# Row tile 0's values projected ahead of the queries, decode attention one slot later, another order of the first loads

## The chip, the cores and the metric

The kernel runs on the 8 cores of one Trainium2 chip. Every core runs the same program on its own inputs, without talking to the others. The metric is the device time in microseconds of the slowest core; a run is over when the last core is done.

## The reference, cut to what matters

One layer of a streaming encoder. A prompt of 2048 rows and 32 new rows of a running stream (the decode rows, 4096 past rows in a cache) go through the same weights.

```python
h = rmsnorm(x, norm_mix_pre)                       # x: (2048, 1024) and (32, 1024)
rq, rk, rv, rg, dq, dk, dv = split(h @ w_in)       # seven blocks of 512 columns
# retention: rope(rq), rope(rk), chunks of 64, a recurrent state per head
# differential attention: rope(dq), rope(dk); keys up to the end of the row's chunk
a = softmax(q1 k1^T) - lam * softmax(q2 k2^T)
o = rms_normalize(a @ v) * subln_w * (1 - lambda_init)
mix = concat(ret_out, diff_out) @ w_out
x = x + rmsnorm(mix, norm_mix_post)
x = x + rmsnorm(square(relu(rmsnorm(x) @ w_up)) @ w_down, norm_ffn_post)
# results: y, k and v of both streams, the retention states of both
```

## The kernel before, in words

Each core owns 256 of the 2048 rows (two row tiles of 128, called own tiles, 14 and 15 in `visit_tile`) and four decode rows, but projects keys and values of all rows itself, so that no core waits for another. The whole is three matmul phases: the projections with attention woven in (to about 550 us), the output projection, and the MLP. Every fp32 product is made of three reduced products of rounded halves: `x_hi w_hi`, `x_hi w_lo`, `x_lo w_hi`. ScalarE (ACT) rounds the high halves (`rows_high`, `split_hi`), VectorE (DVE) subtracts to get the low halves (`rows_low`, `split_lo`).

The first phase is a sequence of 70 slots, `Schedule.proj`. A slot projects one row tile (1024 inputs, 8 steps `k` of 128) by one weight block of 512 columns: 24 matmuls of 128x512. The blocks are DKB, DVB, DQ (keys, values, queries of the differential attention) and RK, RV, RQ, RG. Slot n of before is: 0 (own tile a, DKB), 1 (own tile z, DKB), 2 (tile 0, DKB), 3 (a, DVB), 4 (z, DVB), 5 (a, DQ), 6 (z, DQ), 7 (tile 0, DVB), and from slot 8 on keys and values of the other tiles in turn. All engines walk over the same slots (`for s in range(NU)`), each with its own program order inside a slot, written out by hand, and wait for one another by semaphores.

What matters around the change:

- A row tile's inputs `x_raw` sit in one of three buffers, and a new tile is loaded (`load_x`) once the last projection of the tile before it in that buffer is done. The buffer of visit v is `v % 3`.
- The 32 decode rows are projected on the side, in fp32, straight from the raw weights (`dec_pieces`, L1231): the pieces [0, 1] and [2, 3] of a block of weights, each behind a given step k of a given slot (`dec_at`). A weight block comes in four pieces of 512 KB, and `split_lo` of a piece waits until the decode rows have used it (`s_dp`), as the low half overwrites the raw one.
- Keys and queries are rotated: DVE forms two terms (`terms`, L959 and L966), GpSimd (POOL) adds them (`rotate`, L687), TensorE turns the result at the end of the next slot (`after`, L1283).
- Each row's norm factor needs the tile once more in row layout (`x_rows`): `row_mean` on ACT (L748) and `power` on POOL.
- Decode attention over the cache starts in slot `DEC0`, two slots behind the evacuation of the decode queries, and takes three slots per block of 512 past rows, for 8 blocks and the new rows. `DEC_END` is its last block's slot (31). Prompt attention begins in slot 32 (`ATT`).
- All loads and stores are issued by SyncE (SP), one queue in the order of its program.

Of the kernel before, what the change touches and what calls it, by code (L numbers as in the profile page):

```python
# [12 lines left out]
P = 128  # L13
# [49 lines left out]
class Schedule:  # L63
# [4 lines left out]
    def __init__(self):  # L68
# [9 lines left out]
        order = [(a, DKB), (z, DKB), (0, DKB), (a, DVB), (z, DVB), (a, DQ), (z, DQ), (0, DVB)]  # L78
# [47 lines left out]
        self.dec_evac = {b: slot + 1 for b, slot in self.dec_slot.items()} | {DKB: 4, DVB: 4}  # L126

# [42 lines left out]
def build_program():  # L170
# [14 lines left out]
    xd_d = given("xd", (P, KT * DEC))  # L185
# [4 lines left out]
    gains_d = given("gains", (P, 4 * KT))  # L190
    rope_d = given("rope", (TILES, P, 288))
    tabs_d = given("tabs", (P, TILES * HEADS + 2 * HEADS + TILES + KEY_BLOCKS + 1))
    decay_d = given("decay", (P, N + DEC))
    ident_d = given("ident", (P, P))
# [19 lines left out]
    ident = keep("ident", [P, P])  # L214
    half = keep("minus_half", [P, 4])
    gains = keep("gains", [P, 4 * KT])
    tabs = keep("tabs", [P, TILES * HEADS + 2 * HEADS + TILES + KEY_BLOCKS + 1])
# [20 lines left out]
    def load_weights(sp, b):  # L238
        i = SLOT[b]
        for h in QUARTERS[b]:  # L240
# [45 lines left out]
def mixing(nc, sch, g, ffn):  # L286
# [6 lines left out]
    w_hi, w_lo, kscale, valid, up, vblock = g["w_hi"], g["w_lo"], g["kscale"], g["valid"], g["up"], g["vblock"]  # L293
    s_gains, s_const, s_wlo, s_set = g["s_gains"], g["s_const"], g["s_wlo"], g["s_set"]
# [68 lines left out]
    xdg, droped = place("dec_rows", [P, KT, DEC]), place("dec_rope", [P, 288])  # L363
# [55 lines left out]
    s_xd, s_droped, s_xdg = sem("dec_rows_loaded"), sem("dec_rope_loaded"), sem("dec_rows_scaled")  # L419
# [75 lines left out]
    with nc.Block() as block:  # L495
        @block.sync
        def _(sp):
            def load_x(v):
# [3 lines left out]
                if v >= 3:  # L502
                    sp.wait_ge(s_z, sch.last_of_visit[v - 3] + 1)
                sp.dma_start(x_raw[v % 3][:], g["xt_d"][t].rearrange("p (k n) -> p k n", k=KT)).then_inc(s_x[v % 3], 16)
# [7 lines left out]
            def load_rope(v):  # L512
                if v >= 3:
                    sp.wait_ge(s_rope, sch.ropes_through(v - 3))
                t = sch.visit_tile[v]
                if v < DEC_TILE:
                    sp.dma_start(rope[v % 3][:, 0:96], g["rope_d"][t][:, 192:288]).then_inc(s_rt[v % 3], 16)
                else:
                    sp.dma_start(rope[v % 3][:], g["rope_d"][t][:, 0:192]).then_inc(s_rt[v % 3], 16)
# [31 lines left out]

            load_x(0)
            sp.dma_start(gains[:], g["gains_d"]).then_inc(s_gains, 16)
            sp.dma_start(xdg[:], g["xd_d"].rearrange("p (k n) -> p k n", k=KT)).then_inc(s_xd, 16)
            g["load_weights"](sp, DKB)
            load_x(1)
            load_rows(0)
            sp.dma_start(g["tabs"][:], g["tabs_d"]).then_inc(s_const, 16)
            load_rope(0)
            sp.dma_start(ident[:], g["ident_d"]).then_inc(s_const, 16)  # L560
            load_rows(1)
            load_x(2)
# [87 lines left out]
        def _(pool):  # L650
# [56 lines left out]
            pool.wait_ge(s_const, 16 * 2)  # L707
# [36 lines left out]
        def _(act):  # L744
# [126 lines left out]

# [1093 lines left out]
```

## Time and profile before

| | us |
|---|---|
| median of 3 runs | 786.98 |
| lowest and highest | 785.66 and 788.66 |
| the profiled execution, its own time | 788.76 |
| span of its slowest core (core 7) | 786.9 |
| spans of its other cores | 780.1 to 785.9 |

In the profile a span runs from the first to the last instruction of a core; 1.86 us of the profiled execution lie outside it. A row of the timeline gives start, duration, engine, line, operation, the tiles and, in brackets, how long the engine was idle before and what released it. "PEclk" is the clock that TensorE was granted, 1.00 for 2.4 GHz and 0.50 for 1.2 GHz. TensorE is busy for 97% of the span; the slots from 60 us on run with almost no idle time on it.

### The profile page before, as it was taken

The page shows a single profiled execution, that of the slowest core. Times are in us where ns is not written, and L with a number is a line of the kernel's source. Part 1 is how long each engine was busy: PE and PEld are TensorE (multiplying, and loading weights), DVE is VectorE, ACT ScalarE, POOL GpSimd, SP SyncE. Part 2 cuts the span into 40 slices and gives each one's busy share as a digit, 9 for nine tenths or more (in the row PEclk, how much of TensorE's full clock was granted, in tenths as well). Part 3 has the DMA queues.
Part 4 walks back from the last instruction along what each step waited for, and adds up shares of the span by engine and source line. Part 5 has one row for each costly group of instructions (what it writes and reads, how often), then busy time and mean ns, then how long its engine had stood idle before and what let it go on. Part 6 is the DMA issues. An engine that isn't in the chain of part 4 may idle for free.

```text
span 786.9 us, 15762 instructions; the slowest of 8 cores (780.1 to 786.9 us)
## 1 busy us (share of the span) xinstructions
PE 760.9 (97%) x5207; PEld 646.8 (82%) x5207; DVE 386.8 (49%) x690; ACT 325.4 (41%) x697; POOL 170.1 (22%) x201
## 2 busy tenths in 40 slices
PE   4899999999999989999999999999999999999996
PEld 2677777777777778888888888887999999999995
DVE  3555432222353744436444355544759777744422
ACT  4442333333433432433333343534675465443420
POOL 0212212111120241222332224121233323200000
PEclk9999999999999999999999999999999999999998
DMA  8999877787848453233124212135663446545601
GB/s 254 256 264 269 268 236 258 234 258 246 281 100 165 143 142 88 84 118 87 45 86 124 67 60 68 69 115 181 216 214 109 142 181 214 175 160 202 207 9 55
DMA packets 63580, 126.87 MB, mean 161 GB/s; under 512 B 7440, under 2 KB 34960, under 8 KB 61328
## 3 DMA queue, kind: packets, MB, share of 16 engines
q1 hardware_dynamic: 63504, 125.86, 51.2%
q8 instruction: 47, 0.77, 0.4%
q14 instruction: 29, 0.24, 0.1%
HBM read 110.49 MB, written 15.35 MB: 160 GB/s over the span
## 4 chain that ended last, share of the span: by engine, by line
PE 92%; DVE 2%; issue 2%; DMA 2%; SPq 1%; POOL 1%; ACT 0%; DVEq 0%; POOLq 0%; ACTq 0%
PE bank L1250 47%; PE bank L1553 15%; PE bank L1837 12%; PE bank L1345 4%; PE bank L1316 3%; PE bank L1332 2%; DMA x<-xt 2%; PE bank L1294 2%; PE bank L1231 1%; PE bank L1283 1%; PE bank L1363 1%; PE bank L1387 1%; DVE w_lo L275 0%; PE bank L1372 0%; POOL rotated L687 0%
## 5 line engine op out<-in xcount | busy, mean ns | idle before, releaser
L1250 PE MATMUL bank<-w_hi,rows_hi 128*128 128x512 f32 x560 | 227.5, 406 | 0.1
L1250 PE MATMUL bank<-w_hi,rows_lo 128*128 128x512 f32 x560 | 219.8, 393 | 0.0
L1250 PE MATMUL bank<-w_lo,rows_hi 128*128 128x512 f32 x560 | 219.2, 391 | 0.0
L1250 PEld LDWEIGHTS bank<-w_hi,rows_hi 128*128 128x128 f32 x560 | 106.0, 189 | 31.2 <-issue 11.5
L1250 PEld LDWEIGHTS bank<-w_hi,rows_lo 128*128 128x128 f32 x560 | 105.7, 189 | 23.2
L1250 PEld LDWEIGHTS bank<-w_lo,rows_hi 128*128 128x128 f32 x560 | 106.1, 190 | 19.8
L687 POOL TENSOR_TENSOR rotated<-cos_term,sin_term 128x512 f32<-128x512 f32 x36 | 47.2, 1310 | 304.7 <-DVE sin_term L966 304.7
L275 DVE SCALAR_TENSOR_TENSOR w_lo<-w_raw,gains,w_hi 128x512 fp32r<-128x512 f32 x120 | 83.1, 759 | 36.0 <-ACT w_hi L261 27.0
L1553 PE MATMUL bank<-cols_hi,w_hi 128*128 128x260 f32 x320 | 90.6, 283 | 1.4 <-DVE cols_lo L1702 0.8
L1553 PE MATMUL bank<-cols_hi,w_lo 128*128 128x260 f32 x320 | 90.4, 282 | 0.0
L1553 PE MATMUL bank<-cols_lo,w_hi 128*128 128x260 f32 x320 | 90.2, 282 | 0.0
L821 ACT ACTIVATE probsT<-bank 128x512 f32<-128x512 f32 (+1 forms) x32 | 18.7, 585 | 147.9 <-PE bank L1332 147.9
L261 ACT ACTIVATE w_hi<-w_raw,gains 128x512 fp32r<-128x512 f32 x120 | 75.4, 714 | 3.6 <-DMA w_raw<-wblk 3.6
L1837 PE MATMUL bank<-hidden_hi,w_lo 128*128 128x260 f32 x256 | 72.3, 283 | 0.0
L1837 PE MATMUL bank<-hidden_hi,w_hi 128*128 128x260 f32 x256 | 72.3, 282 | 0.0
L1837 PE MATMUL bank<-hidden_lo,w_hi 128*128 128x260 f32 x256 | 72.1, 282 | 0.0
L272 DVE TENSOR_TENSOR w_lo<-w_raw,w_hi 128x1024 fp32r<-128x1024 f32 x40 | 46.5, 1221 | 43.9 <-ACT w_hi L261 43.9
L1553 PEld LDWEIGHTS bank<-cols_hi,w_hi 128*128 128x128 f32 x320 | 60.1, 188 | 1.8 <-issue 1.8
L1553 PEld LDWEIGHTS bank<-cols_hi,w_lo 128*128 128x128 f32 x320 | 60.1, 188 | 0.0
L1553 PEld LDWEIGHTS bank<-cols_lo,w_hi 128*128 128x128 f32 x320 | 60.1, 188 | 0.0
L812 ACT ACTIVATE probs<-bank,minus_maxima 128x512 f32<-128x512 f32 (+1 forms) x80 | 46.5, 597 | 30.6 <-DVE minus_maxima L1011 30.5
L953 DVE TENSOR_TENSOR rows_lo<-x,rows_hi 128x1024 fp32r<-128x1024 f32 x29 | 37.4, 1290 | 30.3 <-ACT rows_hi L754 30.3
(207 smaller groups left out, 1064.0 us busy)
## 6 DMA issues: line engine op xcount, KB each, us to landing
w_raw<-wblk SPq DMA_DIRECT2D x100, 512.0 KB, 6.1
x<-xt SPq DMA_DIRECT2D x29, 512.0 KB, 4.2
x_rows<-xr SPq DMA_DIRECT2D x16, 512.0 KB, 8.7
cache_kT<-kct SPq DMA_DIRECT2D x8, 1024.0 KB, 7.9
cache_v<-vct SPq DMA_DIRECT2D x8, 1024.0 KB, 7.8
k_hi_scratch<-kT_hi_out SPq DMA_DIRECT2D x16, 256.0 KB, 5.5
k_lo_scratch<-kT_lo_out SPq DMA_DIRECT2D x16, 256.0 KB, 6.0
v_scratch<-v SPq DMA_DIRECT2D x16, 256.0 KB, 5.8
```

What stands on the lines that cost most here:

```text
L261: last = nc.scalar.activation(w_hi[i][:, c], w_raw[i][:, c], ACT.Copy, scale=1.0 if gain is None else gain)
L272: last = nc.vector.tensor_tensor(out=w_lo[i][:, c], in0=w_raw[i][:, c], in1=w_hi[i][:, c].bitcast(F32), op=ALU.subtract)
L275: last = nc.vector.scalar_tensor_tensor(out=w_lo[i][:, c], in0=w_raw[i][:, c], scalar=gain, in1=w_hi[i][:, c].bitcast(F32), op0=ALU.mult, ...
L687: nc.gpsimd.tensor_tensor(out=rn[nr % 3][:], in0=t1[nr % 2][:], in1=t2[nr % 2][:], op=ALU.add).then_inc(s_rot, 1)
L812: last = nc.scalar.activation(p[w % 2][:, c, b * N + c0:b * N + c1], SB[c][:, c0:c1], ACT.Exp, bias=nm[w % 2][:, c, b:b + 1], accum_out=l[ ...
L821: nc.scalar.activation(aT[x % 2][:, 0:n], T[:, 0:n], ACT.Copy).then_inc(s_aev, 1)
L953: nc.vector.tensor_tensor(out=x_lo[v % 3][:], in0=x_raw[v % 3][:], in1=x_hi[v % 3][:].bitcast(F32), op=ALU.subtract).then_inc(s_lo, 1)
L1250: last = nc.tensor.matmul(Z[n % 2][:], x[:, k, :], w[:, k * N:(k + 1) * N], start=(k == 0 and q == 0), stop=(k == KT - 1 and q == 2))
L1316: last = nc.tensor.matmul(SB[c][:, 0:n], l_[rows, j * P:(j + 1) * P], m[rows, b * N:b * N + n], start=(q == 0), stop=(q == 2))
L1345: last = nc.tensor.matmul(O[:, 0:HD], aT[x % 2][:, n * P:(n + 1) * P], vh[:, k * HD:(k + 1) * HD], start=(k == 0), stop=(b == B - 1 and n ...
L1553: last = nc.tensor.matmul(out[:, 0:COLS], w, r, start=(start and q == 0), stop=(stop and q == 2))
L1837: last = nc.tensor.matmul(PB[(FT + d) % WIDE][:, 0:COLS], w, r, start=(k == 0 and q == 0), stop=(k == FT - 1 and q == 2))
```

## The change

Six edits.

1. In `Schedule.proj` tile 0's values (DVB) go ahead of the own tiles' queries (DQ): slots 5, 6, 7 are now (tile 0, DVB), (a, DQ), (z, DQ). Tile 0's buffer is therefore the first to come free, so `buf(v)` and `prior(v)` give visit 3 the buffer of visit 2, visit 4 that of visit 0, and so on.
2. The decode queries are projected in slot 5 where it was 4, and everything that counts from there (decode attention, `DEC0`, `DEC_END`) comes one slot later. The cache loads, `lambdas` and the decode epilogue are moved with it; the sum of the decode squares is now made in the same slot as the transposition before it (`DEC_END + 5`).
3. The first loads have another order: gains and decode rows together, then the first piece of DKB, and only then the first tile; the third tile comes ahead of the second tile's row layout; `pick`, `subw` and `lam` come behind the DQ weights.
4. Four small inputs are merged into two: gains (128 B a row) with the decode rows (1 KB), and the identity (512 B) with the tables (392 B).
5. ACT begins with an activation of one column, which brings its table load to the start, and rounds the first piece of DKB ahead of the first tile. DVE follows in the same order.
6. The third tile is rounded ahead of slot 0, where it was in slot 0.

```diff
@@ Schedule
-        order = [(a, DKB), (z, DKB), (0, DKB), (a, DVB), (z, DVB), (a, DQ), (z, DQ), (0, DVB)]
+        order = [(t, b) for b in (DKB, DVB) for t in (a, z, 0)] + [(a, DQ), (z, DQ)]
...
-            at = self.last_of_visit[v - 3] + 1
+            at = self.last_of_visit[self.prior(v)] + 1
...
-        self.round_at.setdefault(0, []).append(2)
...
+    def buf(self, v):
+        return v % 3 if v < 3 else (v + 2) % 3
+
+    def prior(self, v):
+        return self.buf(v) if v < 6 else v - 3
@@ sync
-                if s in (4, 5):
-                    load_kc(s - 4)
-                if s in (6, 7):
-                    load_vc(s - 6)
+                if s in (5, 6):
+                    load_kc(s - 5)
+                if s in (7, 8):
+                    load_vc(s - 7)
@@ scalar
+            act.wait_ge(s_set, 2)
+            nc.scalar.activation(so[:], half[:, 0:1], ACT.Copy)
+            act.wait_ge(s_gains, 16)
+            g["split_hi"](act, DKB, [0])
             rows_high(0)
-            act.wait_ge(s_gains, 16)
-            g["split_hi"](act, DKB)
+            g["split_hi"](act, DKB, [1, 2, 3])
             rows_high(1)
             row_mean(0)
+            rows_high(2)
             row_mean(1)
...
                     nc.scalar.activation(od[:], DS[:, 0:A], ACT.Copy).then_inc(d_od, 1)
-                if s == DEC_END + 6:
                     act.wait_ge(d_ss, 1)
@@ vector
+            g["split_lo"](dve, DKB, [0])
             rows_low(0)
-            g["split_lo"](dve, DKB)
+            g["split_lo"](dve, DKB, [1, 2, 3])
             rows_low(1)
+            rows_low(2)
...
-                if s == 5:
+                if s == 7:
                     lambdas()
@@ tensor
-                if s == DEC_END + 6:
-                    pe.wait_ge(d_sq, 1)
-                    nc.tensor.matmul(DT[:, 0:A], ones[:], osq[:], start=True, stop=True).then_inc(d_ss, 1)
                 if (wb := att_block(a, TURN)) is not None:
                     turn_probs(*wb)
                 if s < NU:
                     project(s)
+                if s == DEC_END + 5:
+                    pe.wait_ge(d_sq, 1)
+                    nc.tensor.matmul(DT[:, 0:A], ones[:], osq[:], start=True, stop=True).then_inc(d_ss, 1)
```

The loads that SyncE issues first, in the kernel before (the number behind a tile is its buffer: `x_79`, `x_82`, `x_85` are the inputs of tiles a, z and 0; `w_raw_52`, `_55`, `_58` are DKB, DVB, DQ; `x_rows` is the row layout, `lambdas`, `subw` and `pick` are small constants):

```order
L504 DMA x_79<-xt 128x1024
L553 DMA gains<-gains 128x32
L554 DMA dec_rows<-xd 128x256
L242 DMA w_raw_52<-wblk 128x1024 x4
L504 DMA x_82<-xt 128x1024
```

```order
L510 DMA x_rows_165<-xr 128x1024
L504 DMA x_85<-xt 128x1024
L517 DMA rope_88<-rope 128x96
L517 DMA rope_89<-rope 128x96
L242 DMA w_raw_55<-wblk 128x1024 x4
L510 DMA x_rows_164<-xr 128x1024
L567 DMA dec_rope<-rope 128x288
L568 DMA pick<-pick 128x18
L569 DMA subw<-subln 128x128
L570 DMA lambdas<-lam 128x256
L510 DMA x_rows_165<-xdr 128x1024
L242 DMA w_raw_58<-wblk 128x1024 x4
```

The same two stretches of SyncE in the changed kernel (`x_78`, `x_84`: tiles a and 0; `w_raw_51`, `_54`, `_57`: DKB, DVB, DQ):

```order
L559 DMA gains_dec_rows<-gains_xd 128x288
L248 DMA w_raw_51<-wblk 128x1024
L511 DMA x_78<-xt 128x1024
L248 DMA w_raw_51<-wblk 128x1024 x3
```

```order
L511 DMA x_84<-xt 128x1024
L517 DMA x_rows_163<-xr 128x1024
L524 DMA rope_87<-rope 128x96
L524 DMA rope_88<-rope 128x96
L248 DMA w_raw_54<-wblk 128x1024 x4
L517 DMA x_rows_162<-xr 128x1024
L573 DMA dec_rope<-rope 128x288
L517 DMA x_rows_163<-xdr 128x1024
L248 DMA w_raw_57<-wblk 128x1024 x4
L576 DMA pick<-pick 128x18
L577 DMA subw<-subln 128x128
L578 DMA lambdas<-lam 128x256
```

The first piece of weights has passed the first tile, tile 0's inputs have passed a row layout, and three constants have moved behind the DQ weights. What lies ahead of `x_rows` of tile 0 (the second `x_rows_164`, now `x_rows_162`) is the same set of bytes as before.

Where decode attention ends, on VectorE, in slots 35 and 36 of the kernel before:

```order
L1011 TENSOR_REDUCE minus_maxima_108<-bank 128x1 x2
L1094 SCALAR_TENSOR_TENSOR dec_o<-dec_o_last_block,dec_factor,dec_o 128x128
L959 SCALAR_TENSOR_TENSOR cos_term_91<-bank,rstd,rope_89 128x512
L966 SCALAR_TENSOR_TENSOR sin_term_93<-bank,rstd,rope_89 128x4x64 x2
...
L1030 TENSOR_SCALAR joined_factor_112<-block_factor,row_factor,minus_lambda 128x5
L275 SCALAR_TENSOR_TENSOR w_lo_56<-w_raw_55,gains,w_hi_54 128x512 x8
```

And in the changed kernel:

```order
L1102 TENSOR_SCALAR dec_o<-dec_o_blocks,dec_factor 128x128
L1104 SCALAR_TENSOR_TENSOR dec_o<-dec_o_blocks,dec_factor,dec_o 128x128 x7
L969 SCALAR_TENSOR_TENSOR cos_term_90<-bank,rstd,rope_87 128x512
L976 SCALAR_TENSOR_TENSOR sin_term_92<-bank,rstd,rope_87 128x4x64 x2
...
L1040 TENSOR_SCALAR joined_factor_111<-block_factor,row_factor,minus_lambda 128x5
L1104 SCALAR_TENSOR_TENSOR dec_o<-dec_o_last_block,dec_factor,dec_o 128x128
L281 SCALAR_TENSOR_TENSOR w_lo_55<-w_raw_54,gains_dec_rows,w_hi_53 128x512 x8
```

The eight additions of the decode outputs now end slot 35, and the ninth stands right ahead of the low halves of the RV weights in slot 36.

## Rows read from the trace of the kernel before

**Rows 1.** The page, busy time of TensorE: us, share, instructions.

```profile
PE 760.9 (97%) x5207; PEld 646.8 (82%) x5207; DVE 386.8 (49%) x690; ACT 325.4 (41%) x697; POOL 170.1 (22%) x201
```

**Rows 2.** Spans by core.

```profile
core 2: 780.1 us, clock 0.997
core 3: 784.4 us, clock 0.998
core 4: 781.6 us, clock 0.997
core 7: 786.9 us, clock 0.994
```

**Rows 3.** TensorE's timeline, transposes ending slot 3, cores 2, 3, 4, 7 in turn.

```profile
41.26 0.63 PE L1283 MATMUL bank<-ident,rotated 128*128 128x128 f32 x4
...
44.19 0.63 PE L1283 MATMUL bank<-ident,rotated 128*128 128x128 f32 x4 [0.59 <-POOL rotated L687]
...
42.37 0.63 PE L1283 MATMUL bank<-ident,rotated 128*128 128x128 f32 x4 [0.37 <-POOL rotated L687]
...
48.03 0.60 PE L1283 MATMUL bank<-ident,rotated 128*128 128x128 f32 x4
```

**Rows 4.** Waits of TensorE, core 7, first 60 us: total, times, longest.

```profile
PE bank L1231 <- DMA w_raw<-wblk: 10.7, 2, 9.3
PE bank L1231 <- issue: 2.8, 1, 2.8
PE bank L1283 <- POOL rotated L687: 1.1, 1, 1.1
```

**Rows 5.** Timeline of TensorE, core 7: second decode piece and first projection.

```profile
11.82 1.08 PE L1231 MATMUL bank<-w_raw,dec_rows 128*32 128x128 f32 x16 [1.45 <-DMA w_raw<-wblk]
12.84 0.79 PE L1250 MATMUL bank<-w_hi,rows_hi 128*128 128x512 f32 x1
```

**Rows 6.** Timeline of ScalarE, core 7: tile 0 rounded, its squares, DVB's high halves.

```profile
23.49 1.06 ACT L754 ACTIVATE rows_hi<-x 128x1024 fp32r<-128x1024 f32 x1 [0.74 <-DMA x<-xt]
...
31.99 1.06 ACT L748 ACTIVATE x_rows<-x_rows 128x1024 f32<-128x1024 f32 x1 [1.78 <-DMA x_rows<-xr]
...
33.34 5.00 ACT L261 ACTIVATE w_hi<-w_raw,gains 128x512 fp32r<-128x512 f32 x8
```

**Rows 7.** Timeline of ScalarE, squares of tile 0's rows, cores 2, 3, 4 in turn.

```profile
29.66 1.06 ACT L748 ACTIVATE x_rows<-x_rows 128x1024 f32<-128x1024 f32 x1 [1.55 <-DMA x_rows<-xr]
...
32.57 1.06 ACT L748 ACTIVATE x_rows<-x_rows 128x1024 f32<-128x1024 f32 x1 [3.13 <-DMA x_rows<-xr]
...
30.78 1.06 ACT L748 ACTIVATE x_rows<-x_rows 128x1024 f32<-128x1024 f32 x1 [1.97 <-DMA x_rows<-xr]
```

**Rows 8.** Timelines of VectorE and GpSimd, core 4: from DVB's low halves to rotation.

```profile
33.62 5.51 DVE L275 SCALAR_TENSOR_TENSOR w_lo<-w_raw,gains,w_hi 128x512 fp32r<-128x512 f32 x8 [4.02 <-ACT w_hi L261]
...
40.72 1.29 POOL L687 TENSOR_TENSOR rotated<-cos_term,sin_term 128x512 f32<-128x512 f32 x1 [7.47 <-DVE sin_term L966]
```

**Rows 9.** Core 7: TensorE's idle time in slot 2, and the clock behind it.

```profile
40.13 0.41 PE L1231 MATMUL bank<-w_raw,dec_rows 128*32 128x128 f32 x2 [2.78 <-issue]
...
40.00:44.00 4.00, 3.87 (x13) 3.07 (x14) 3.35 (x6) 1.84 (x4) 0.34 (x1) 0.60 0.91 321
```

**Rows 10.** DMA queues, core 7, 36 to 38 us: packets, MB, share of 16 engines.

```profile
q8 instruction: 1, 0.02, 3.2%
```

**Rows 11.** Timeline of ScalarE, core 4: squares of the decode rows.

```profile
37.94 1.06 ACT L748 ACTIVATE x_rows<-x_rows 128x1024 f32<-128x1024 f32 x1 [0.32 <-DMA x_rows<-xdr]
```

**Rows 12.** Core 7, slots 35 to 38: VectorE, then TensorE.

```profile
258.86 0.54 DVE L1094 SCALAR_TENSOR_TENSOR dec_o<-dec_o_last_block,dec_factor,dec_o 128x128 f32<-128x128 f32 x1
...
269.74 5.39 DVE L275 SCALAR_TENSOR_TENSOR w_lo<-w_raw,gains,w_hi 128x512 fp32r<-128x512 f32 x8 [0.48 <-ACT w_hi L261]
...
278.86 0.50 PE L1316 MATMUL bank<-k_hi,q_hi 64*128 64x512 f32 x2 [0.73 <-ACT probs L812]
...
281.26 0.63 PE L1332 MATMUL bank<-ident,probs 128*128 128x128 f32 x4 [1.44 <-DVE probs L1037]
```

More of the change, by code:

```diff
@@ L213, in build_program @@
     ones = keep("ones", [P, P])
-    ident = keep("ident", [P, P])
+    both = keep("ident_tabs", [P, P + TILES * HEADS + 2 * HEADS + TILES + KEY_BLOCKS + 1])
+    ident, tabs = both[:, 0:P], both[:, P:]
     half = keep("minus_half", [P, 4])
-    gains = keep("gains", [P, 4 * KT])
-    tabs = keep("tabs", [P, TILES * HEADS + 2 * HEADS + TILES + KEY_BLOCKS + 1])
+    gains_xd = keep("gains_dec_rows", [P, 4 * KT + KT * DEC])
+    gains, xdg = gains_xd[:, 0:4 * KT], gains_xd[:, 4 * KT:].rearrange("p (k n) -> p k n", k=KT)
     subw = keep("subw", [P, HD])
@@ L236, in build_program, with load_weights @@
     s_set, s_dp = sem("constants_set"), sem("dec_projected_pieces")
-    def load_weights(sp, b):
+    def load_weights(sp, b, pieces=None):
         i = SLOT[b]
-        for h in QUARTERS[b]:
+        for h in QUARTERS[b] if pieces is None else pieces:
             c = slice(h * KT * N // PIECES, (h + 1) * KT * N // PIECES)
@@ L362, in mixing @@
     kTd, qTd, vnd = place("dec_kT", [P, HEADS * DEC]), place("dec_qT", [P, HEADS * DEC]), place("dec_v", [P, HD])
-    xdg, droped = place("dec_rows", [P, KT, DEC]), place("dec_rope", [P, 288])
+    droped = place("dec_rope", [P, 288])
     dt1, dt2, drn = (place(f"dec_{n}", [P, HD]) for n in ("cos_term", "sin_term", "rotated"))
@@ L909, in _ @@
                     dec_probs(b)
-                if s == 8:
+                if s == 9:
                     act.wait_ge(s_lsum, 2)
@@ L977, in terms @@
                     dve.wait_ge(s_rot, nr - 1)
-                rope_terms(Z[n % 2][:], t1[nr % 2], t2[nr % 2], rs[:, tile:tile + 1], rope[v % 3],
+                rope_terms(Z[n % 2][:], t1[nr % 2], t2[nr % 2], rs[:, tile:tile + 1], rope[sch.buf(v)],
                            HD // 2 if b in (RK, RQ) else DK // 2).then_inc(s_rope, 1)
@@ L1053, in lambdas @@
                 nc.vector.tensor_reduce(out=lsum[:, 1:2], in_=lam[:, 2, :], axis=AX.X, op=ALU.add).then_inc(s_lsum, 1)
-                dve.wait_ge(s_const, 16 * 2)
+                dve.wait_ge(s_const, 16)
                 dve.wait_ge(s_more, 16 * 2)
                 steps(dve, nc.vector.tensor_scalar(subw[:], subw[:], 1.0 - LAMBDA_INIT, None, ALU.mult))
-                steps(dve, nc.vector.tensor_tensor(out=subdiag, in0=subw[:], in1=ident[:], op=ALU.mult))
+                steps(dve, nc.vector.tensor_tensor(out=subdiag, in0=subw[:], in1=ident, op=ALU.mult))
                 steps(dve, nc.vector.tensor_reduce(out=subcol[:], in_=subdiag, axis=AX.X, op=ALU.add))
@@ L1248, in project @@
                         pe.wait_ge(s_wlo, PIECES * b + 1 + k // (KT // PIECES))
-                    for q, (x, w) in enumerate(three(x_hi[v % 3], x_lo[v % 3], w_hi[i], w_lo[i])):
+                    for q, (x, w) in enumerate(three(x_hi[sch.buf(v)], x_lo[sch.buf(v)], w_hi[i], w_lo[i])):
                         last = nc.tensor.matmul(Z[n % 2][:], x[:, k, :], w[:, k * N:(k + 1) * N],
@@ L1946 @@
         xr = np.ascontiguousarray(rows.reshape(TILES - 1, P, D))
-        in_maps.append({"xr": xr, "xdr": np.ascontiguousarray(np.tile(xs[dec], (HEADS, 1))), "xt": xt, "xd": across(xs[dec]), "xo": xo, "wblk": wblk, "gains": gains, "rope": rope, "tabs": tabs,
-                        "decay": decay, "ident": ident, "pick": pick, "lam": lam, "subln": np.asarray(diff_subln),
+        in_maps.append({"xr": xr, "xdr": np.ascontiguousarray(np.tile(xs[dec], (HEADS, 1))), "xt": xt, "xo": xo, "wblk": wblk, "gains_xd": np.concatenate([gains, across(xs[dec])], axis=1), "rope": rope, "ident_tabs": np.concatenate([ident, tabs], axis=1),
+                        "decay": decay, "pick": pick, "lam": lam, "subln": np.asarray(diff_subln),
                         "state": state, "kct": kct, "vct": vct})
```

63 lines of the change are left out of this document (30 added, 33 removed).

## The prediction, made before the changed kernel ran

> **What bounds the kernel now.** I read the busy time first, then the spans of the cores, then the waits of TensorE, then the timelines of the first 60 us. TensorE is busy for 760.9 us of 786.9 [rows 1]. What the change can win lies in the 26 us that are left, and what it touches of these is nearly all in the first 48 us: on core 7, 10.7 us for the first weights, 2.8 us of "issue", 1.1 us for a rotation [rows 4].
>
> One comparison settles most of the question. Take the start of the transposes that end slot 3 [rows 3] from the span of the same core [rows 2]: 780.1 - 41.26 = 738.8 on core 2, 740.2 on core 3, 739.2 on core 4, 786.9 - 48.03 = 738.9 on core 7. From there on all cores take 739.5 us, give or take 0.7. The differences between cores, nearly 7 us, arise before that point. So I need two things: when slot 3 ends in the changed kernel, and whether the 739.5 us behind it change.
>
> Slot 3's end has a floor of its own. The start of the squares of tile 0's rows on ScalarE is 29.66, 32.57 and 30.78 us on cores 2, 3 and 4 [rows 7], and the transposes follow 11.60, 11.62 and 11.59 us later [rows 3]. The chain between them: the squares (1.06 us), then in ScalarE's order the high halves of the DVB weights, on core 7 at 33.34 [rows 6]; VectorE's eight low halves, 5.51 us in one piece, then the two rotation terms, and GpSimd's addition at 40.72, of 1.29 us, on core 4 [rows 8]; 0.36 us later TensorE. The squares in turn start when their rows land: the row of each of the three cores names that transfer as its releaser. So for these cores the end of slot 3 is set by a DMA, not by TensorE, which waited 0.59 and 0.37 us there on cores 3 and 4 and arrived just in time on core 2.
>
> Core 7 is late for another reason. Its floor is 31.99 + 11.6 = 43.6 us, and it is at 48.03: 4.4 us late. TensorE stood for 2.78 us inside the decode projection of slot 2, with 30 of 32 records done and nothing shown as its releaser, and then had a granted clock of 0.60 for 4 us, which is 4 x 0.40 = 1.6 us more [rows 9]; together 4.4. Between 36 and 38 us one packet of the instruction queue was moved [rows 10]. I read the stall as an instruction fetch that came late through a busy DMA.
>
> **The start.** To the second piece of weights, whose landing starts core 7's second decode piece at 11.82 and with it the first projection at 12.84 [rows 5], the same bytes are loaded as before, in another order: the first piece no longer waits behind the tile. One issue of about 0.4 us is gone. ScalarE and VectorE have the first piece's halves ready early, so the decode piece of 1.08 us behind the second landing is what is left. The table load is paid before the weights land; it was hidden already. I take 0.5 us earlier; bounds 0 (the landing does not move) and 1.3 us (the whole wait of 1.45 less what a second landing needs).
>
> **The rotation of slot 0.** VectorE's low halves of tile 0 stand ahead of the terms of slot 0, and tile 0 lands at 23.49 [rows 6]. It is now one transfer earlier, about 2 us, and the wait of 1.1 us [rows 4] has no reason from there. But the second row layout is one transfer later, and GpSimd does both first norm factors ahead of the rotation: a new wait of 0 to 0.5 us may stand in its place. Gain 0.6 to 1.1, taken as 0.8.
>
> So TensorE reaches slot 3 some 1.3 us sooner. **This gain ends at the floor.** What lies ahead of tile 0's rows in the queue is the same set of bytes; they were issued about 11 us ahead of their landing, so the queue, not the issue, sets when they land. Two fewer small transfers may bring them 0.3 us forward (bounds 0 and 0.7). Cores 2, 3 and 4 therefore end slot 3 where they did, less 0.3 us. The 1.3 us turn into a wait for GpSimd's rotation at the transposes of slot 3.
>
> **The stall.** Only the cores that stand above their floor can gain, and these set the time. Here the loads have changed: between the rows of tile 0 and the decode rows stood four small transfers of 0.35 MB in all, and the squares of the two tiles are 37.94 - 30.78 = 7.2 us apart on core 4 [rows 7, 11], where 0.86 MB at the 321 GB/s of a good stretch [rows 9] would take 2.7. So `pick`, `subw` and `lam`, with the rotation table, cost up to 4.5 us of DMA time, just ahead of the packet of 36 to 38 us. They now come behind the DQ weights. I expect the packet sooner and the stall gone or under 1 us. Then core 7 would end slot 3 at 43.3 and the slowest core is core 3, at 43.9.
>
> **Slots 4 to 34.** The same matmuls in another order. The DQ weights are needed a slot later and land sooner, tile 3 is loaded in slot 6 as before, the cache a slot later. TensorE waited nowhere there. In slot 7 VectorE now has `lambdas` and the decode queries together, some 5 us beside terms and low halves; the terms of slot 7 come late, but I find them done about 2 us ahead of the transposes that need them. Nothing, bounds 0 and +0.5.
>
> **Slots 35 to 38.** Here attention starts, and VectorE is the bound: its eight low halves at 269.74 run for 5.39 us without a gap, and TensorE waits 0.73 and 1.44 us for what follows [rows 12]. The ninth addition, 0.54 us, now stands ahead of them, where 0.48 us were idle; the eight additions push slot 35's terms back by perhaps 0.2. So +0.3 us (0 to 0.8). The sum of squares in slot 37 makes TensorE wait for ScalarE, behind the probabilities; queued behind are the scores, which waited for the same probabilities, and then the transposes that start at 281.26 whatever TensorE did before. So this wait falls into the 1.44 us; if that cover were gone it would cost some 0.5.
>
> **The sum.** For the profiled execution: core 3, 784.4 - 0.3 + 0.3 = 784.4 us, plus 1.86 outside the span: 786.3, against its own 788.76. That execution lay 1.8 us above the median. The fastest of the three, 785.66, leaves 785.66 - 1.86 - 739.5 = 44.3 us for slot 3's end, the floor of core 3: it can have had no long stall. With the stall gone every execution is like that one, between 785.6 and 786.3. I take **786.0 us**, 0.1% under the median of 786.98.
>
> **The rivals.**
> *The stall stays* (0.30). For it: its place in TensorE's program is unchanged up to slot 4, and the DQ weights keep the queue as full as the constants did. The stall then moves with TensorE by 0.5 to 1.3 us, at most, and +0.3 of slot 36 comes on top: 786.98 - 0.8 + 0.3 = 786.5 us (785.8 to 787.6). The Trainium skill, Runtime: NRT & Kernel Launch, Instruction fetch mechanics, says that a sequencer fetches blocks of 16 KiB by its own DMA queue while it runs the block before, and that this is mostly hidden. By that rule the 2.78 us are no fetch, and moving the constants would not remove them; the packet seen beside the stall speaks for the fetch.
>
> *The gain is not capped* (0.08). If tile 0's rows land 1 to 3 us sooner, because the small rows of 128 to 512 bytes cost more than I think, the floor goes down with them and TensorE's 1.3 us count: 784.3 us (782.5 to 785).
>
> *Slower: the fetch gets behind the DQ weights* (0.08). Four pieces of 512 KB, 2.1 MB, at 321 GB/s are 6.5 us; before, 0.2 MB of constants stood there. It costs from the point where the packet lands later than TensorE, 1.3 us sooner now, asks for it. With half of those 6.5 us on top of the old stall: 786.98 + 3.3 + 0.3 - 0.5 = 790.1, up to 793. Against it: the packet has a queue of its own, and on core 2 TensorE never waited.
>
> *Slots 35 to 38 or slot 7 cost more* (0.09). The wait for the squares and VectorE's lateness add up, 0.5 + 0.8, with a little in slot 8: 786.0 + 1.3 = 787.3 us.
>
> **How the numbers follow.** The forecast has 0.45, 785.2 to 786.8. Range: 784.4 to 788.3, which leaves out the fetch behind the weights and most of the uncapped case. About 0.5%, 3.9 us, is what a measurement of this kernel can tell from no change. Faster than 783.05 needs slot 3's end under 41 us on every core, half of the uncapped case and little else: 0.05. Slower than 790.9 is a part of the fetch case: 0.05. Within: 0.90.
>
> **What would show it.** Right: on cores 2, 3 and 4 the transposes of slot 3 wait 1 to 2 us for GpSimd, 11.6 us behind the squares; the squares start within 0.7 us of before; span less slot 3's end is 739 to 741 on all cores; no issue wait over 1 us in slot 2. Wrong: slot 3 ending 2 us sooner on core 2; an issue wait of 2 us or more in slot 2; TensorE idle over 1 us in slots 7 to 9; the waits of slots 37 and 38 over 3 us together.

## The result, and the profile after

The changed kernel takes 791.36 us (median of 7 executions, 790.09 to 792.82), the kernel before 788.01 us beside it (7 executions, 785.66 to 788.66). The ratio is 1.0046, 95% interval 1.003 to 1.0061: a small loss, where no change was forecast. 786.0 us missed it by 5.4, and the range ended at 788.3. Of the 5.4 us, 3.4 are the loss against the kernel before; the other 2.0 are what the forecast lay under the 788.01 that this kernel took here. In some executions of any of these kernels pairs of cores have a granted clock near 0.96 or lower; spans and stretches below are those of cores above 0.985, and an execution is called undisturbed if all eight were.

The page's busy row and the spans of the changed kernel, which answer to [rows 1, 2]:

```profile
PE 762.1 (96%) x5207; PEld 647.4 (82%) x5207; DVE 385.3 (49%) x690; ACT 325.1 (41%) x698; POOL 170.5 (22%) x201
```

```profile
core 2: 787.6 us, clock 0.993
core 3: 789.8 us, clock 0.992
core 4: 788.3 us, clock 0.992
core 7: 788.6 us, clock 0.993
```

Core 2 had 780.1 us before, core 3 784.4. Every core is slower, not only the last one, and every granted clock is lower.

**Slot 3's floor held, as forecast.** TensorE's transposes that end slot 3 (L1294; before L1283, [rows 3]), cores 2, 3, 4 and 7 in turn:

```profile
42.31 0.60 PE L1294 MATMUL bank<-ident_tabs,rotated 128*128 128x128 f32 x4
...
44.10 0.63 PE L1294 MATMUL bank<-ident_tabs,rotated 128*128 128x128 f32 x4 [1.41 <-POOL rotated L693]
...
42.83 0.63 PE L1294 MATMUL bank<-ident_tabs,rotated 128*128 128x128 f32 x4 [1.38 <-POOL rotated L693]
...
43.71 0.63 PE L1294 MATMUL bank<-ident_tabs,rotated 128*128 128x128 f32 x4 [1.43 <-POOL rotated L693]
```

ScalarE's squares of tile 0's rows on cores 3 and 7, which answer to [rows 6, 7], and TensorE's waits on core 7 in its first 60 us (total, times, longest), which answer to [rows 4]:

```profile
32.55 1.06 ACT L754 ACTIVATE x_rows<-x_rows 128x1024 f32<-128x1024 f32 x1 [4.18 <-DMA x_rows<-xr]
...
32.15 1.06 ACT L754 ACTIVATE x_rows<-x_rows 128x1024 f32<-128x1024 f32 x1 [4.32 <-DMA x_rows<-xr]
```

```profile
PE bank L1242 <- DMA w_raw<-wblk: 9.8, 2, 6.6
PE bank L1294 <- POOL rotated L693: 1.4, 1, 1.4
PE bank L1261 <- DVE w_lo L281: 1.1, 1, 1.1
```

The issue wait of 2.8 us is gone, and slot 3 ends 11.55 us behind the squares, on core 7 now as on core 3. What TensorE gained at the start it waits out at the floor, on core 7 in two waits: 1.1 us for DVB's low halves and 1.4 for the rotation. Over the eight cores the median of the first projection's start went from 12.91 to 12.18 us, that of slot 3's end only from 43.24 to 43.18. Core 2 is the exception: it begins 0.24 us later than before, doesn't wait, and ends slot 3 1.05 us later.

**The loss lies behind it.** Span less slot 3's end is 745.7 us on core 3 and 744.9 on core 7, before 740.2 and 738.9. The slowest core hides half of it: core 7 ended slot 3 at 48.03 us before, core 3 does at 44.10 now, so its span grows only from 786.9 to 789.8. I cut the rest at three places of TensorE's timeline: the first decode pieces of slot 36, the transposition of the probabilities in slot 38 (`turn_probs`) and the state matmuls that end slot 38. Medians of the 8 cores of each profile, in us:

| stretch | before | after | |
|---|---|---|---|
| slot 3's end to slot 36 | 218.27 | 219.48 (218.20 to 220.32) | +1.2 |
| slot 36 to turn_probs of slot 38 | 14.97 | 16.68 | +1.7 |
| turn_probs to state matmuls | 5.95 | 8.56 (8.31 to 8.72) | +2.6 |
| from there to the end | 499.75 | 500.32 | +0.6 |

*Slots 36 to 38.* TensorE, core 7 of the changed kernel, where [rows 12] had 0.73 and 1.44 us:

```profile
276.76 0.37 PE L1485 MATMUL bank<-dec_oT_squares,ones 128*128 128x16 f32 x2 [1.84 <-ACT dec_oT_squares L929]
277.10 0.50 PE L1327 MATMUL bank<-k_hi,q_hi 64*128 64x512 f32 x2
...
279.75 1.08 PE L1343 MATMUL bank<-ident_tabs,probs 128*128 128x128 f32 x4 [1.69 <-DVE probs L1047]
```

VectorE on the same core: the second of the eight operations that add up `dec_o` (the first only scales), with what GpSimd did beside it; then the last of the eight, slot 35's terms, the ninth addition, the low halves of RV, and the join of two probability tiles that TensorE waits for:

```profile
256.13 1.07 DVE L1104 SCALAR_TENSOR_TENSOR dec_o<-dec_o_blocks,dec_factor,dec_o 128x128 f32<-128x128 f32 x1 [0.17 <-DVE dec_o L1102]
...
256.02 1.04 POOL L697 TENSOR_TENSOR rotated<-rotated,ident_tabs 128x512 f32<-128x512 f32 x1
```

```profile
260.01 0.35 DVE L1104 SCALAR_TENSOR_TENSOR dec_o<-dec_o_blocks,dec_factor,dec_o 128x128 f32<-128x128 f32 x1 [0.17 <-DVE dec_o L1104]
260.74 0.75 DVE L969 SCALAR_TENSOR_TENSOR cos_term<-bank,rstd,rope 128x512 f32<-128x512 f32 x1 [0.38 <-DVE dec_o L1104]
...
267.12 0.34 DVE L1104 SCALAR_TENSOR_TENSOR dec_o<-dec_o_last_block,dec_factor,dec_o 128x128 f32<-128x128 f32 x1
267.57 5.39 DVE L281 SCALAR_TENSOR_TENSOR w_lo<-w_raw,gains_dec_rows,w_hi 128x512 fp32r<-128x512 f32 x8
...
278.16 1.44 DVE L1047 SCALAR_TENSOR_TENSOR probs<-probs,joined_factor 128x512 f32<-128x512 f32 x1 [2.56 <-POOL probs L735]
```

The same join in the kernel before, and what GpSimd did beside it; then GpSimd in the changed kernel:

```profile
280.36 0.75 DVE L1037 SCALAR_TENSOR_TENSOR probs<-probs,joined_factor 128x512 f32<-128x512 f32 x1 [2.59 <-POOL probs L729]
...
280.21 2.91 POOL L733 TENSOR_TENSOR dec_rstd<-dec_meansq,minus_half 128x16 f32<-128x16 f32 x1
```

```profile
277.01 2.04 POOL L735 TENSOR_TENSOR probs<-probs,joined_factor 128x512 f32<-128x512 f32 x2
279.01 3.36 POOL L739 TENSOR_TENSOR dec_rstd<-dec_meansq,minus_half 128x16 f32<-128x16 f32 x1
```

Slot 36's decode pieces start 3.23 us sooner on core 7 than before (263.07, 266.30). The low halves start only 2.17 us sooner (267.57 against 269.74): 1.06 us are lost, and the row of the terms shows where, behind `dec_o`. Most of the delay is not the moved work itself: the second of the eight operations takes 1.07 us, on this core and within 0.01 us on the seven others, where in the kernel before, in slot 34 with GpSimd idle, it took 0.35. So GpSimd's rotation beside it accounts for 0.72 us of the delay. The join then starts 1.03 us late and takes 1.44 us instead of 0.75: another 0.69. Together 1.72, the whole of what this stretch grew by on core 7. Beside the join GpSimd ran the second scaling, where before it ran the small power.

*The clock.* Windows of core 7: busy time of PE, PEld, DVE, ACT and POOL, then granted clock, DMA share and GB/s:

```profile
275.00:280.00 5.00, 1.55 (x10) 1.13 (x11) 2.44 (x4) 1.78 (x7) 4.86 (x5) 0.86 0.62 166
280.00:285.00 5.00, 5.00 (x15) 4.02 (x15) 1.46 (x3) 2.51 (x6) 4.17 (x3) 0.50 0.82 114
285.00:290.00 5.00, 5.00 (x29) 4.06 (x27) 0.00 (x0) 0.00 (x0) 0.00 (x0) 0.96 0.05 15
```

In the kernel before it was 1.00 in all three; the middle one:

```profile
280.00:285.00 5.00, 3.74 (x19) 3.21 (x20) 2.71 (x4) 2.51 (x6) 5.00 (x4) 1.00 0.83 268
```

In the changed kernel, behind a stretch in which TensorE worked 1.55 of 5 us, it runs 5 us at 0.50, which is 1.2 GHz, 15 matmuls where 30 would fit. That is the +2.6 us, the largest part of the loss, and no wait in the profile names it.

*Slot 30.* On core 3, SyncE and ScalarE, then VectorE and TensorE:

```profile
189.91 2.13 SPq L248 DMA_DIRECT2D w_raw<-wblk  x4
...
197.93 0.94 SPq L536 DMA_DIRECT2D cache_v<-vct  x1
198.97 0.41 SPq L517 DMA_DIRECT2D x_rows<-xr  x1
```

```profile
210.31 1.06 ACT L754 ACTIVATE x_rows<-x_rows 128x1024 f32<-128x1024 f32 x1 [5.71 <-DMA x_rows<-xr]
...
217.31 5.39 DVE L281 SCALAR_TENSOR_TENSOR w_lo<-w_raw,gains_dec_rows,w_hi 128x512 fp32r<-128x512 f32 x8 [1.85 <-ACT w_hi L267]
...
225.97 0.63 PE L1294 MATMUL bank<-ident_tabs,rotated 128*128 128x128 f32 x4 [1.64 <-POOL rotated L693]
```

Before, on the same core, the last cache values went out ahead of the RK weights, and the rows were used 4.4 us sooner, though slot 3 ended at nearly the same time (44.19, 44.10):

```profile
183.75 0.35 SPq L529 DMA_DIRECT2D cache_v<-vct  x1
190.29 2.47 SPq L242 DMA_DIRECT2D w_raw<-wblk  x4
...
205.94 1.06 ACT L748 ACTIVATE x_rows<-x_rows 128x1024 f32<-128x1024 f32 x1 [0.80 <-DMA x_rows<-xr]
```

So my theory after the result: all of it but the last 0.6 us is the decode attention one slot later. It puts eight additions on VectorE ahead of terms and beside GpSimd's rotation, a sum behind ScalarE's probabilities, a scaling beside the join, and 1 MB of cache values behind 2 MB of weights; the waits then drop the clock. The rivals: the new loads, or the new order of slots and buffers.

### The profile page after: what moved, and what is told of

The parts are those of the page before. It is cut to its first block, busy times and chain, and to the rows that moved or that the text cites. A ratio compares the mean times of both kernels' runs of the same rounds, so it can differ in the third digit from the quotient of the medians.

```text
span 789.8 us, 15761 instructions; the slowest of 8 cores (786.1 to 789.8 us)
## 1 busy us (share of the span) xinstructions
PE 762.1 (96%) x5207; PEld 647.4 (82%) x5207; DVE 385.3 (49%) x690; ACT 325.1 (41%) x698; POOL 170.5 (22%) x201
## 4 chain that ended last, share of the span: by engine, by line
PE 85%; DMA 5%; DVE 4%; issue 2%; ACT 1%; POOL 1%; SPq 1%; DVEq 0%; ACTq 0%; POOLq 0%
PE bank L1261 42%; PE bank L1564 14%; PE bank L1848 12%; DMA x_rows<-xr 5%; PE bank L1356 4%; PE bank L1327 3%; PE bank L1343 2%; PE bank L1305 2%; DVE w_lo L281 1%; PE bank L1294 1%; PE bank L1374 1%; PE bank L1398 1%; PE bank L1242 1%; DVE sin_term L976 0%; ACT x_rows L754 0%
## 5 line engine op out<-in xcount | busy, mean ns | idle before, releaser
L281 DVE SCALAR_TENSOR_TENSOR w_lo<-w_raw,gains_dec_rows,w_hi 128x512 fp32r<-128x512 f32 x120 | 82.9, 759 | 44.4 <-ACT w_hi L267 31.2
L267 ACT ACTIVATE w_hi<-w_raw,gains_dec_rows 128x512 fp32r<-128x512 f32 x120 | 75.3, 713 | 7.1 <-DMA w_raw<-wblk 7.1
L1021 DVE TENSOR_REDUCE minus_maxima<-bank 128x1 f32<-128x512 f32 (+1 forms) x64 | 40.7, 666 | 21.9 <-PE bank L1327 20.0
```

The costliest lines, as they stand in the source:

```text
L267: last = nc.scalar.activation(w_hi[i][:, c], w_raw[i][:, c], ACT.Copy, scale=1.0 if gain is None else gain)
L281: last = nc.vector.scalar_tensor_tensor(out=w_lo[i][:, c], in0=w_raw[i][:, c], scalar=gain, in1=w_hi[i][:, c].bitcast(F32), op0=ALU.mult, ...
L1021: nc.vector.tensor_reduce(out=nm[w % 2][:, c, b:b + 1], in_=SB[c][:, 0:n], axis=AX.X, op=ALU.max, negate=True).then_inc(s_nm, 1)
```

## The experiments

Eleven runs of ten kernels follow; e2 and e10 are the same kernel. They ran in three sets (e1 to e4, e5 to e8, e9 to e11), each with the kernel before beside it. The spans are medians over the cores compared in all executions, n of them. The stretches are medians over such cores of one profiled execution.

| kernel | span of a core (n), before beside it | slot 3 to 36 | 36 to 38 | turn_probs to state |
|---|---|---|---|---|
| before | | 218.27 | 14.97 | 5.95 |
| after | 787.1 (56), with the result | 219.48 | 16.68 | 8.56 |
| e1 only decode later | 786.6 (30), 782.4 | 218.41 | 16.67 | 8.12 |
| e2 only loads | 782.5 (14), 782.4 | 218.20 | 14.98 | 5.96 |
| e3 three repairs | 783.5 (22), 782.4 | 218.48 | 15.03 | 5.94 |
| e4 squares first | 786.7 (22), 782.4 | 218.49 | 16.67 | 7.56 |
| e5 additions in slot 34 | 784.7 (78), 782.8 | 219.13 | 15.72 | 7.28 |
| e6 power in slot 37 | 785.7 (82), 782.8 | 219.08 | 15.97 | 7.53 |
| e7 four repairs | 782.8 (82), 782.8 | 217.93 | 15.03 | 5.96 |
| e8 decode back | 783.8 (86), 782.8 | 218.31 | 14.97 | 5.96 |
| e9 four, turn_probs late | 780.8 (30), 783.3 | 217.91 | 19.57 for both | |
| e10 only loads, again | 782.6 (28), 783.3 | 218.25 | 14.97 | 5.96 |
| e11 RK weights sooner | 785.2 (8), 783.3 | 217.94 | 16.66 | 7.80 |

### e1: the kernel before with decode attention later, and nothing else

```diff
-    DEC0 = sch.dec_evac[DQ] + 2
+    DEC0 = sch.dec_evac[DQ] + 3
```

with the sum of the squares in slot `DEC_END + 5` and the cache loads one slot later, as in the changed kernel.

> The kernel before, with decode attention and its epilogue one slot later (and the sum of the decode squares in the slot of the transposition before it, the cache loads one slot later), nothing else. Theory A (the loss of the changed kernel is made by the later decode attention): about 5 to 6 us slower than the kernel before, ratio 1.006 to 1.008; in the trace span less slot 3's end is 744 to 746 instead of 739.5, with waits of 1 to 2 us for ACT dec_oT_squares and for DVE probs in slots 37 and 38 and a granted clock near 0.5 for some 5 us at 280 to 285. Theory B (the order of loads, of slots or of buffers makes the loss): no change, ratio 1.000, span less slot 3's end 739 to 740.

Undisturbed executions took 790.52 and 791.25 us, that of the kernel before 786.73. TensorE's waits on core 7 in e1:

```profile
273.87 0.37 PE L1473 MATMUL bank<-dec_oT_squares,ones 128*128 128x16 f32 x2 [1.85 <-ACT dec_oT_squares L918]
276.85 1.03 PE L1331 MATMUL bank<-ident,probs 128*128 128x128 f32 x4 [1.59 <-DVE probs L1036]
```

The two waits, the 16.67 us and the fallen clock are all there with the old loads and the old order: theory A, with 4.2 us on the median core. Span less slot 3's end is 743.5 (741.9 to 745.9), a little less than expected; the last stretch has 499.93 here, not 500.3. This profile has the loads of before, and its longest issue wait in slot 2 is 0.34 us: the stall of 2.78 us is not in every execution of these loads.

### e2 and e10: the new first loads alone

The changed kernel with the old order of slots and buffers and the old decode slots, of which this is the first part:

```diff
-        order = [(t, b) for b in (DKB, DVB) for t in (a, z, 0)] + [(a, DQ), (z, DQ)]
+        order = [(a, DKB), (z, DKB), (0, DKB), (a, DVB), (z, DVB), (a, DQ), (z, DQ), (0, DVB)]
```

> The changed kernel with the old order of slots, the old buffers, the old place of decode attention and its epilogue; the new order of the first loads, the merged inputs, the early first activation and the early rounding stay. Theory A: span less slot 3's end back at 739 to 740 on all cores, no issue wait over 1 us in the first 45 us, slowest core near 784: 785.5 to 786.5 us, ratio 0.997 to 0.999. Theory B (the loads cost it): span less slot 3's end stays at 744 to 746, 790 to 792 us, ratio 1.003 to 1.006.

> The kernel before with the new first loads alone, timed again in more rounds, since of the first timing no undisturbed run was left. If the stall of slot 2 in the kernel before comes now and then and the constants' place takes it away: the slowest core 0.5 to 1.5 us less, ratio 0.998 to 0.9995, no issue wait over 0.5 us on any core in the first 48 us. If the loads do nothing: 1.000.

Slots 3 to 38 are those of before, so the loads make none of the loss there. The median core is level in e2 and 0.7 us faster in e10. Of e10's cores 5 of 28 are above 785 us, of the kernel before beside it 19 of 66. The ratio of e10 is 0.999 (0.9973 to 1.0007), no difference, and no execution of e10 was undisturbed. The last stretch has 500.34 us in both, with one wait of 0.6 us for `o_scaled`. With the new loads every core compared has this wait; with the old ones it is core 3 of eight in the kernel before and cores 1 and 3 in e1. So the 0.6 us of the first table come with the loads and merged inputs. Why was not tried.

### e4: the squares ahead of the probabilities

```diff
+                if s == DEC_END + 5:
+                    act.wait_ge(d_ot, 1)
+                    nc.scalar.activation(osq[:], DS[:, 0:A], ACT.Square).then_inc(d_sq, 1)
+                    nc.scalar.activation(od[:], DS[:, 0:A], ACT.Copy).then_inc(d_od, 1)
                 if (wb := att_block(a, 1)) is not None:
                     probs(*wb)
```

> The changed kernel with ScalarE's squares of the decode rows and their copy ahead of the probabilities of slot 37, so that TensorE doesn't wait for them; nothing else. If the loss in slots 37 and 38 is the sum of both waits: the wait of 1.84 us goes, that for VectorE's join stays at about 3.3 us, since the join ends when it did; time about as the changed kernel, 790.5 to 791.5. If the wait for the squares is what delays the scores and with them the rest: 1.5 to 4 us less, 787 to 789.

TensorE on core 7:

```profile
276.01 0.50 PE L1328 MATMUL bank<-k_hi,q_hi 64*128 64x512 f32 x2 [1.64 <-ACT probs L818]
279.07 0.63 PE L1344 MATMUL bank<-ident_tabs,probs 128*128 128x128 f32 x4 [2.10 <-DVE probs L1048]
```

The wait for the squares goes and the scores behind it wait for the probabilities instead, 1.64 us; `turn_probs` comes when it did, 16.67 us. So the prediction was right that this wait falls into other waits. I had expected 3.3 us for the second one; both together are 3.7. The one undisturbed execution took 790.13 us.

### e5 and e6: one delay each

```diff
                 if s == DEC_END + 2:
                     dec_factors()
-                if s == DEC_END + 3:
                     dec_join(range(DB - 1))
```

> The changed kernel with the eight additions of dec_join one slot sooner (slot 34, behind the factors); the squares of the decode rows stay where the changed kernel has them. The kernel with the squares first alone has shown the join of slot 38 ending when it did, so the delay must be VectorE's or GpSimd's. If the eight additions delay VectorE's chain (terms of slot 35, low halves of RV, GpSimd's scaling) by 1.0 us: from the decode pieces of slot 36 to the turned probabilities of slot 38 15.7 us instead of 16.68 (before: 14.97); the last 0.7 belong to GpSimd's power. With the idle time shorter the clock may stay up: then the next stretch is 5.9 instead of 8.6 us. Time 787.5 to 790. If VectorE's additions don't matter: 16.7 and 790.5 to 792.

```diff
-                if s == DEC_END + 6:
+                if s == DEC_END + 5:
                     pool.wait_ge(d_mo, 1)
```

> The changed kernel with GpSimd's power of the decode rows one slot sooner, behind the first scaling and ahead of the second; nothing else. If VectorE's join of 1.44 us (before 0.75) is slowed by the second scaling beside it: the join is back near 0.75 us, the turned probabilities come 0.7 us sooner (stretch of 16.0 instead of 16.68 us); time 789.5 to 791. If the power has nothing to do with it: join 1.44 us, 16.7 us.

The additions cost 16.68 - 15.72 = 0.96 us, the power 16.68 - 15.97 = 0.71: both as expected. In e5, with the eight back in slot 34, the second of them takes 0.35 us again on all cores. The undisturbed executions take 789.3 us in e5 and 790.2 in e6, the kernel before beside them 787.8; the ratios are 1.0017 (0.9994 to 1.004) and 1.0028 (1.0005 to 1.0052), so e5 alone is not told from no change. The join of slot 38 in e6, core 0:

```profile
276.93 0.75 DVE L1047 SCALAR_TENSOR_TENSOR probs<-probs,joined_factor 128x512 f32<-128x512 f32 x1 [2.56 <-POOL probs L735]
```

In the changed kernel GpSimd's second scaling starts about 0.1 us ahead of the join, and the join takes 1.44 us; beside the power it takes 0.75 in both kernels. The Trainium skill, SBUF — State Buffer, section "SBUF: two separate sides", says that a VectorE operation with two inputs in SBUF and a GpSimd operation that reads SBUF contend for one shared port pair as an exclusive lock, held by whichever starts first for its whole instruction. The join beside the scaling fits that roughly: the two scalings end at 279.05, 0.89 us behind the join's start, so by the rule it would take 0.89 + 0.75 = 1.64 us, an estimate, and it took 1.44. The join beside the power doesn't, though the power reads two SBUF tiles: the join starts 0.15 us behind it (280.36, 280.21) and would have waited some 2.8 us more by that rule, but took 0.75. What decides between the two, no run here tells; the price of the pairing is measured.

### e3 and e7: the repairs together

e3 has the edits of e4, e5 and e6. e7 adds the weights of RK one slot sooner:

```diff
-    load_w_at[sch.second - 8] = (RK, DQ)
+    load_w_at[sch.second - 9] = (RK, DQ)
```

> The changed kernel with three repairs, decode attention still one slot later: the eight additions of dec_join one slot sooner, behind the factors; ScalarE's squares of the decode rows and their copy ahead of the probabilities; GpSimd's power one slot sooner. Theory A, in detail (VectorE's chain and the wait for the squares, and the clock that falls after them): from the decode pieces of slot 36 to the state matmuls of slot 38 the time goes back by 4 to 4.5 us, no clock under 0.9 there; 786.5 to 787.5 us, ratio 0.998 to 1.000, since the 1.1 us of slot 30 stay. Theory B (the later decode costs in another way, the three places don't matter): 790 to 792.

> The kernel with the three repairs (additions, squares, power) and a fourth: the RK weights are loaded one slot sooner (slot 25), so that they are off the queue when the last cache values, which come one slot later in the changed kernel, are issued. If the waits of slot 30 come from that collision (the row layout landing 3 to 5 us late in slot 28): row layout lands near 205 instead of 210, no wait for the rotation or the probabilities in slots 30, the stretch from slot 3's end to slot 36 back at 218.2 on all cores (218.0 to 220.3 with the collision), span less slot 3's end 739.5 to 740.5; 785 to 786.5 us, ratio 0.997 to 1.000. If not: the stretch stays at 218 to 220.3 and the time is 787 to 788.

e3 brings slots 36 to 38 back to 15.03 us; its one undisturbed execution took 787.98. Slot 3 to 36 still varies, 217.98 to 219.46. In e7 it is 217.88 to 217.99 on all eight cores. The ratio of e7 to the kernel before is 0.997 (0.9952 to 0.9988), 786.2 against 787.8 us in the undisturbed executions: decode attention one slot later costs nothing once its four collisions are gone. What e7 has over the kernel before is not the median core, which is level, but the slow ones: above 785 us are 3 of its 82 cores and 36 of 240. The new loads alone don't explain that, as e8 below has them too and 13 of 86. What does stays open.

On three cores of e7 the clock fell nonetheless, with the same waits as on the others (0.7 and 1.4 us). Windows of core 4:

```profile
275.00:280.00 5.00, 5.00 (x18) 4.04 (x18) 1.97 (x2) 2.52 (x6) 4.60 (x4) 0.69 0.76 122
280.00:285.00 5.00, 5.00 (x33) 4.12 (x32) 0.93 (x2) 0.00 (x0) 0.00 (x0) 1.00 0.37 117
```

### e11: the weights alone

The last diff, in the changed kernel alone.

> The changed kernel with the RK weights loaded one slot sooner, nothing else. If the collision with the last cache values makes the waits of slot 30: the stretch from slot 3's end to slot 36 is 217.9 to 218.2 us on all cores (218.2 to 220.3 in the changed kernel) and there is no wait of TensorE in slot 30; the waits of slots 37 and 38 stay as they are, 16.68 us. Time 789 to 790.

TensorE has no wait in slot 30 on any core compared, and the stretch is 217.88 to 217.98; the rest is as in the changed kernel. On core 7 ScalarE waited 5.93 us for the row layout of slot 28 in the changed kernel (5.71 on core 3, above); here it waits 0.25:

```profile
204.10 1.06 ACT L754 ACTIVATE x_rows<-x_rows 128x1024 f32<-128x1024 f32 x1 [0.25 <-DMA x_rows<-xr]
```

### e8: the new order of slots with the old decode slots

```diff
-    DEC0 = sch.dec_evac[DQ] + 2
+    DEC0 = sch.dec_evac[DQ] + 1
```

> The changed kernel (new order of slots, of buffers and of loads) with decode attention and its epilogue back in the slots of the kernel before: it starts one slot behind the decode queries instead of two. Theory A (all of the loss stands in the later decode attention, none in the order of slots, buffers and loads): span less slot 3's end 739 to 740.5 plus what slot 7 costs, where TensorE may wait 0 to 2 us for VectorE's decode queries; 785.5 to 788 us. Theory B (the order of slots or buffers costs): waits in slots 30, 37 or 38 remain, 789 to 792.

The epilogue and the cache loads go back with it, and VectorE makes the decode queries ahead of `lambdas` in slot 7. Theory A again: 740.1 us behind slot 3, slots 36 to 38 as before. The ratio is 0.9992 (0.9976 to 1.0009): the order of slots and buffers makes none of the loss in slots 30 and 36 to 38. It isn't free: TensorE waits 0.4 to 0.5 us for the decode queries on three of the eight cores, and the median core takes 783.8 us against 782.8, of which 0.6 is the last stretch, as in every kernel with the new loads.

### e9: turn_probs behind half a projection

The two waits of [rows 12] were in the kernel before too. e9 is e7, and TensorE projects while VectorE joins:

```diff
                     if k == KT - 1:
                         last.then_inc(s_z, 1)
+                    if n == ATT + TURN and k == 3:
+                        turn_probs(0, 0)
...
-                if (wb := att_block(a, TURN)) is not None:
+                if (wb := att_block(a, TURN)) is not None and wb != (0, 0):
```

> The kernel with the four repairs, and in slot 38 the first transposition of the probabilities stands behind step 3 of the projection instead of ahead of it, so that TensorE projects while VectorE joins. If the wait of 1.43 us in slot 38 is what TensorE loses there and its clock falls because of the two waits: the stretch from slot 36's decode pieces to the state matmuls gets 1.4 us shorter (19.5 instead of 21.0 us where the clock stays) and no core shows a clock under 0.9 in 275 to 285; 784.5 to 785.5 us, ratio 0.995 to 0.997. If the wait only moves (VectorE and GpSimd are the bound and the next one waits): 786 us as the kernel with four repairs.

Slot 36 to the state matmuls takes 19.57 us on the four cores compared (e7: 21.0), and the wait is gone, not moved. Windows of core 7:

```profile
272.00:277.00 5.00, 5.00 (x26) 3.89 (x27) 1.95 (x3) 0.67 (x2) 5.00 (x4) 1.00 0.88 247
277.00:282.00 5.00, 5.00 (x34) 4.13 (x33) 2.55 (x3) 1.85 (x5) 2.39 (x3) 1.00 0.53 103
```

The median core takes 780.8 us against 783.3, and none of 30 is above 785. The ratio is 0.996 (0.9939 to 0.9981); no execution of either was undisturbed. By the median core, 2.5 us under the kernel before where e7 is level with it, this is the fastest version here; the ratios of e7 (0.997) and e9 (0.996) are not told apart by their intervals.

## Why the prediction was wrong

- **The start and the rotation of slot 0, 1.3 us sooner together: right in size on the median core.** The first projection starts 0.7 us sooner (forecast 0.5), the transposes that end slot 1 1.1 us sooner (27.98, 26.87). On core 2 both are later, by 0.2 and 1.3.
- **Slot 3's floor: right.** Slot 3 ends 11.55 us behind the squares on cores 3, 4 and 7. The wait for GpSimd is 1.38 to 1.43 us there. Core 2 has none, where the prediction asked for 1 to 2 us, and ends 11.83 us behind the squares. The wait for DVB's low halves ahead of it, up to 1.2 us, was not in the prediction. The 0.3 us that the rows should land sooner did not come: the squares are 0.8, 0.0 and 0.5 us later on cores 2, 3 and 4.
- **The stall: gone in the profile, but its weight was misread.** e1 shows at most 0.34 us of it with the old loads. It belongs to some executions, and its cause (the fetch read from one packet of the instruction queue) stays an inference. Whether the loads trim the slowest core by the 1.0 us that was forecast (786.98 to 786.0) is not shown: e10's ratio has 1 in its interval, and 5 of 28 cores above 785 us against 19 of 66 are few.
- **Slots 4 to 34, "nothing, bounds 0 and +0.5": wrong, +1.2 us, up to 2.0.** In slots 7 to 9 TensorE waits nowhere, as the step had it; the loss is in slot 30. The step said "the cache a slot later" and stopped. Every transfer that moves needs its new neighbours in the queue looked up; the RK weights stood two rows further on.
- **Slots 35 to 38, "+0.3 us (0 to 0.8)": the step that failed.** It measured 1.7 us of delay and 2.6 of clock. Three terms were off. The eight additions were put at "perhaps 0.2" and cost 0.96: slot 34 has no terms on VectorE, slot 35 has, and in slot 35 they run beside GpSimd's rotation, which makes one of them 0.72 us longer. Without that the 0.2 would have stood (0.96 - 0.72, an estimate). GpSimd's order was not costed: its power leaves the join's side and a scaling comes there, 0.71. And the clock was not in the sum, though [rows 9] show what it does behind a long idle: there were 2.2 us of waits close together in [rows 12], to which more were added. With the clock the two stretches of this step make 4.3 us where 0.3 stood.
- **Behind slot 38: nothing in the sum, +0.6 us on the median core.** It comes with the new loads, and its cause stays open.
- **"This wait falls into the 1.44 us": right** as to `turn_probs` (e4). It still adds to TensorE's idle time close ahead of the clock's fall.
- **The rivals.** "Slots 35 to 38 or slot 7 cost more" had the right place, 0.09 of chance and 1.3 us of price: the mechanism without the clock. The sign "waits of slots 37 and 38 over 3 us together" came true, at 3.53.
- The sum as it should have stood, for core 3's own span: 784.4 with slot 3 at 44.1 as before, and 2.0 + 1.7 + 2.4 for the three stretches, less 0.7 for the last, which this core had before: 789.8.

## What to carry to other kernels

When work moves by a slot, make a table of the slot it leaves and the slot it enters for every engine and queue, and cost it by what stands there, not by its own duration: what it delays, and what it now runs beside. Two waits of TensorE close together are to be priced with the clock behind them: here 2.6 us for 1.4 us of added waiting. And a wait that the tuned kernel already has (1.44 us) is worth removing by moving TensorE's instruction behind work that is ready, before anything upstream is made faster.

## What the runs showed of the hardware

The longer TensorE's idle time close ahead, the more often the clock fell; with the same waits it fell on some cores and not on others. With 0.7 and 1.4 us of waits in slots 37 and 38 (before, e2, e3, e7, e8, e10) the stretch behind them took over 7 us instead of 5.95 on 8 of 36 cores; with 0.87 and 1.71 us (e5) on 5 of 8; with 1.84 us and up to 1.7 (after, e1, e6, e11) on 27 of 28, the last (e6) at 6.63; with 1.64 and 2.1 (e4) on 8 of 8; with the second wait gone (e9) on none of 4. A VectorE operation of 0.75 us (128x512) took 1.44 beside a GpSimd operation on the same tile, and 0.75 beside GpSimd's power on a small one. One of 0.35 us (128x128) took 1.07 beside a GpSimd operation on other tiles.
